# Five small moves in a four-layer block: where modulation products, a Silu, row copies and the halves of a gate sum go

## The diff under test

Five edits. Where a gap of four units takes two pairs of modulation products, the pairs go ahead of the third and the fourth unit instead of the second and the fourth. One pair moves from the first gap of a memory head turn to the last gap of the turn ahead of it. The gate's accumulator becomes two, for even and odd row blocks; a row block waits for the one two before it, and the sum over partitions adds both halves in PSUM. ScalarE's Silu of the gate chunk moves from step 2 of a group to step 1, in three of the four groups. VectorE makes the splits, and the rotations, of a unit ahead of the copy of modulation rows instead of behind it.

```diff
     out, n = [], len(units)
     places = [-(-(j + 1) * n // (pairs + 1)) for j in range(pairs)]
-    if pairs == 2 and n in (3, 4):
-        places = [1, 3]
+    if (n, pairs) == (3, 2):
+        places = [2, 3]
...
-                     + [(DIL, 0, (1, 3, 1, 1), (0, 1, 1, 1)), (DIL, 1, (1, 2, 1, 1), (0, 1, 1, 1)), (DIL, 2, (1, 2, 1, 1), (0, 1, 1, 0)),
-                        (MEM_OD, 0, (1, 1, 1, 1), (1, 1, 1, 1)), (MEM_OD, 1, (1, 2, 1, 0), (0, 0, 0, 0))],
+                     + [(DIL, 0, (1, 3, 1, 1), (0, 1, 1, 1)), (DIL, 1, (1, 2, 1, 1), (0, 1, 1, 1)), (DIL, 2, (1, 2, 1, 1), (0, 1, 1, 1)),
+                        (MEM_OD, 0, (1, 1, 1, 1), (0, 1, 1, 1)), (MEM_OD, 1, (1, 2, 1, 0), (0, 0, 0, 0))],
...
-        GACC = d_y[:, 3 * 1024:3 * 1024 + CHUNK]
+        GACC = d_y[:, 3 * 1024:4096].rearrange("p (b n) -> p b n", b=2)
...
                 for k in range(4):
-                    mm = pe.matmul(PS[:, 7, 2 * P + k:2 * P + k + 1], GACC[:, k * P:(k + 1) * P], SEL[:, 2:3], start=True, stop=True)
+                    for half in range(2):
+                        mm = pe.matmul(PS[:, 7, 2 * P + k:2 * P + k + 1], GACC[:, half, k * P:(k + 1) * P], SEL[:, 2:3],
+                                       start=(half == 0), stop=(half == 1))
                 mm.then_inc(s_gsum, 1)
...
-                    if s == 2:
+                    if s == 1:
                         take_chunk(i, 3, RG, 2, 0, silu=True)
...
                     U = POS[unit]
+                    lo_to(split_behind(U - 1))
+                    ropes_behind(*unit)
                     if U in ROWS_BY:
                         mod_rows(ROWS_BY[U])
-                    lo_to(split_behind(U - 1))
-                    ropes_behind(*unit)
...
-                    rows, by, acc = raw(U)[:, k % 2 * CHUNK:(k % 2 + 1) * CHUNK], CS[:, 2 * k:2 * k + 1], GACC
-                    if k == 0:
+                    rows, by, acc = raw(U)[:, k % 2 * CHUNK:(k % 2 + 1) * CHUNK], CS[:, 2 * k:2 * k + 1], GACC[:, k % 2, :]
+                    if k < 2:
                         ins = dve.tensor_scalar(acc, rows, by, None, ALU.mult)
                     else:
-                        dve.wait_ge(s_gm, i * 16 + k)
+                        dve.wait_ge(s_gm, i * 16 + (k - 1))
```

## The computation

```python
def second_block(x, c, ctx, c_ctx, mod_w, mod_b, norm_g, ...):
    sc, scc = jax.nn.silu(c), jax.nn.silu(c_ctx)
    for i in range(DEPTH):                       # DEPTH = 2
        shift, scale, gate = jnp.split(sc @ mod_w[i] + mod_b[i], 3, axis=-1)
        cshift, cscale, cgate = jnp.split(scc @ mod_w[i] + mod_b[i], 3, axis=-1)
        h_lat = rms_norm_2(x, norm_g[i]) * (1.0 + scale[:, None]) + shift[:, None]
        h_ctx = rms_norm_2(ctx, norm_g[i]) * (1.0 + cscale) + cshift
        ...                                      # i = 0: rglru_mixer, i = 1: diff_attn_mixer
        x = x + gate[:, None] * y_lat

def diff_attend(q, k, v, lam):
    s = jnp.einsum("bhcqd,bhckd->bhcqk", q, k).astype(jnp.float32)
    p = jax.nn.softmax(s, axis=-1)
    attn = p[:, :, 0] - lam * p[:, :, 1]
    return jnp.einsum("bhqk,bhkv->bhqv", attn.astype(v.dtype), v)

    # in diff_attn_mixer
    o = rms_norm_2(o, subln_g) * (1.0 - lam_init)
    return (o * jax.nn.silu(g)) @ w_out
```

## Where the time went without the edit

| what | value |
|---|---|
| median of 3 runs | 2507.64 us (2507.42 to 2507.87) |
| profiled execution, its own time | 2507.87 us |
| profiled execution, span | 2506.0 us |
| granted TensorE clock, mean | 0.999 |
| TensorE busy (PE) | 2475.9 us, 99% of the span |
| weight loads (PEld) | 1942.2 us, 78% |
| VectorE (DVE) busy | 1478.1 us, 59% |
| ScalarE (ACT) busy | 1178.3 us, 47% |
| TensorE idle at L1286 for ScalarE's copies of L1820 | 2.9 us in 5 waits, longest 0.7 us |

### Its profile

The page is one execution under the profiler, slowest core; times in us unless marked ns, Lnnn a source line. Parts: engine busy times, 40 slices in busy tenths (PEclk is TensorE's granted clock), DMA queues, the critical chain, the costliest instruction groups (busy, mean ns, idle before and its releaser), DMA issues.

```text
span 2506.0 us, 31492 instructions
## 1 busy us (share of the span) xinstructions
PE 2475.9 (99%) x11984; PEld 1942.2 (78%) x11984; DVE 1478.1 (59%) x1951; ACT 1178.3 (47%) x1741; POOL 266.1 (11%) x140
## 2 busy tenths in 40 slices
PE   8999999999999999999999999999999999999998
PEld 7887777777777677788877777788887887878877
DVE  6644445554545555566777767733746476665775
ACT  6644444643444444455655565624525334253463
POOL 0000000000000000002555555100300000000000
PEclk9999999999999999999999999999999999999999
DMA  7567777737787777765333333324434344354434
GB/s 276 172 207 259 254 255 249 234 98 234 238 272 249 231 266 252 245 229 154 94 96 92 96 92 92 118 91 135 136 109 152 126 128 148 114 153 128 126 105 148
DMA packets 278131, 429.43 MB, mean 171 GB/s; under 512 B 14566, under 2 KB 93180, under 8 KB 277116
## 3 DMA queue, kind: packets, MB, share of 16 engines
q1 hardware_dynamic: 276720, 422.35, 52.9%
q10 hardware_dynamic: 1292, 5.45, 0.5%
HBM read 425.64 MB, written 2.10 MB: 171 GB/s over the span
## 4 chain that ended last, share of the span: by engine, by line
PE 96%; DVE 2%; ACT 1%; issue 1%; DMA 0%; ACTq 0%; DVEq 0%; SPq 0%
PE ps L769 67%; PE ps L1157 13%; PE ps L842 3%; PE ps L1140 2%; PE ps L1268 1%; PE ps L920 1%; PE ps L947 1%; PE ps L1286 1%; PE ps L820 1%; PE ps L1112 1%; PE ps L853 1%; PE ps L932 1%; DMA ring<-in_att_w_in 0%; PE ps L897 0%; PE ps L1277 0%
## 5 line engine op out<-in xcount | busy, mean ns | idle before, releaser
L1415 ACT CAST ring_hi<-ring 128x1024 fp32r<-128x1024 f32 (+2 forms) x598 | 619.6, 1039 | 958.7 <-PE ps L769 535.1
L1939 DVE TENSOR_TENSOR ring_lo<-ring,ring_hi 128x1024 fp32r<-128x1024 f32 (+2 forms) x520 | 627.2, 1212 | 642.4 <-ACT ring_hi L1415 640.2
L769 PE MATMUL ps<-ring_hi,act_hi 128*128 128x512 f32 (+2 forms) x1272 | 512.8, 403 | 4.1 <-ACT proj L1494 2.0
L769 PE MATMUL ps<-ring_hi,act_lo 128*128 128x512 f32 (+2 forms) x1272 | 491.8, 387 | 0.0
L769 PE MATMUL ps<-ring_lo,act_hi 128*128 128x512 f32 (+2 forms) x1272 | 490.5, 386 | 0.0
L769 PE MATMUL ps<-ring_hi,features_hi 128*128 128x512 f32 x1152 | 457.7, 397 | 3.2 <-DVE features_lo L2704 2.2
L769 PE MATMUL ps<-ring_hi,features_lo 128*128 128x512 f32 x1152 | 449.2, 390 | 0.0
L769 PE MATMUL ps<-ring_lo,features_hi 128*128 128x512 f32 x1152 | 448.7, 389 | 0.0
L769 PEld LDWEIGHTS ps<-ring_hi,act_hi 128*128 128x128 f32 x1272 | 239.5, 188 | 107.1 <-issue 44.8
L769 PEld LDWEIGHTS ps<-ring_hi,act_lo 128*128 128x128 f32 x1272 | 239.4, 188 | 50.7
L769 PEld LDWEIGHTS ps<-ring_lo,act_hi 128*128 128x128 f32 x1272 | 240.1, 189 | 41.9
(11 more groups left out here) (276 smaller groups left out, 2454.3 us busy)
## 6 DMA issues: line engine op xcount, KB each, us to landing
ring<-in_mod_w SPq DMA_DIRECT2D x192, 512.0 KB, 4.8
ring<-in_att_w_in SPq DMA_DIRECT2D x128, 512.0 KB, 3.7
ring<-in_ev_w_in SPq DMA_DIRECT2D x104, 512.0 KB, 4.5
ring<-in_od_w_in SPq DMA_DIRECT2D x96, 512.0 KB, 4.6
ring<-in_lru_w_in SPq DMA_DIRECT2D x64, 512.0 KB, 4.1
ring<-in_ev_w_out SPq DMA_DIRECT2D x40, 512.0 KB, 4.8
ring<-in_lru_w_out SPq DMA_DIRECT2D x40, 512.0 KB, 3.7
ring<-in_od_w_out SPq DMA_DIRECT2D x36, 512.0 KB, 4.9
```

Source lines behind the costliest of these rows:

```text
L769: mm = pe.matmul(PS[:, bank, 0:n], a, w[:, k - k0, :], start=(k == k_first and j == 0), stop=(k == k_last and j == 2))
L1415: act.copy(high(U, n), raw(U, n)).then_inc(s_hi, 1)
L1939: dve.tensor_tensor(out=low(U, n), in0=raw(U, n), in1=high(U, n).bitcast(F32), op=ALU.subtract).then_inc(s_lo, 1)
```

## Forecast, written ahead of the run

The prediction took TensorE to bound the kernel, busy for 2475.9 of 2506.0 us. It summed +2.9 us for added matmuls and -2 us for splits to about +0.9 us, and forecast 2508.3 us, between 2503.5 and 2511.5.

## Timing with the edit

Change in run time: +0.52%.

The changed kernel takes 2521.02 us, median of 5 runs (2520.04 to 2523.21); the kernel before, run beside it, took 2507.64 us (median of 5 runs, 2507.42 to 2509.69). The ratio is 1.0052, 95% interval 1.0038 to 1.0067: slower by 13.4 us, or 0.5%. The profiled execution took 2520.05 us with a span of 2518.2 us, 12.2 us longer than the span before.

What follows compares the result with a forecast made beforehand.

Steps and rivals of the forecast that it cites:

- no change that counts: Whole kernel: time stays the same, chance 0.82, against 0.12 for faster and 0.06 for slower.
- The sum of +0.9 us: Whole kernel: +2.9 us for added matmuls less 2 us saved by the earlier splits, about +0.9 us.
- The splits ahead of the copy of the rows: VectorE's splits go ahead of the modulation row copy, so TensorE's weight loads wait less: 1 to 2 us saved.
- Moving pairs of products: TensorE's pairs of modulation products move but keep their number: 0, perhaps a microsecond saved.
- The 12 added matmuls of the gate's sums: TensorE's three gate column sums take eight matmuls each instead of four: about 2.9 us more.
- a few hundredths: VectorE not waiting between the gate's two halves: a few hundredths of a microsecond saved each.
- The Silu: ScalarE's gate Silu with two table loads, 3.65 us, fits a 4.21 us gap one step earlier: counted 0.
- The way to a slower end: ScalarE's Silu does not fit, Exp table reloaded behind the wait: three groups lose 1.3 us each, about 2514 us; chance 0.06.

## Looking back

### Why the prediction was wrong

The prediction was 2508.3 us, in a range of 2503.5 to 2511.5, with no change that counts as the likeliest case. Measured were 2521.02 us, slower by 13.4 us and 9.5 us above the range. (The sum of +0.9 us would have given 2508.5 us; the difference of 0.2 us has no part in the miss.)

**The main cause.** TensorE sums each chunk of modulation rows with a product that needs VectorE's copy of the rows. The change moved the copy behind two splits in VectorE's list, and at two of the 21 chunks it brought the last products and the sum together, so that no unit of other work stands between. TensorE then waited 1.9 us at one chunk, 0.8 and 2.2 us at two others, where it waited 0.0 us before, and behind both long waits a window of 10 us shows a granted clock of 0.83, 1.7 us lost each to a stretch at 1.2 GHz. With both parts undone and the rest of the change kept, the waits were gone and the kernel took 2511.71 us against 2508.31 us for the kernel before beside it. With only the copy put back ahead of the splits it took 2515.51 us, with only the products put back 2516.26 us, so each of the two parts costs time without the other (all nine runs with only the products put back lie above all eleven with both undone): by the medians 3.8 us for the places (2515.51 - 2511.71) and 4.6 us for the order of the copy (2516.26 - 2511.71). Together they make about 10 of the 13.4 us (13.4 - 3.4), more than the 8.4 us of the two singly: the wait at the first of the three chunks is 0.84 us with the places alone, 1.44 us with the order alone and 1.88 us with both. The other 3.4 us are what the gate's halves and the Silu's step cost together.

Step by step:

- *The splits ahead of the copy of the rows were to save 1 to 2 us.* This is the step that failed first. The prediction named VectorE's idle time at the copies, 13.4 us, and took one wait of 1.7 us among the weight loads, where 0.8 us is usual, for a split that comes too late. Nothing came back. That wait stood at a place where TensorE was busy at half clock, and it is there or not as the half clock is there or not, whatever the order of the copy; TensorE itself waited for splits 0.2 us in all, in the first 30 us. And the prediction did not ask who waits for the copy. VectorE's idle time did fall, to 4.8 us, but in its place TensorE waited 4.9 us for VectorE, and only that lies on the path: the order alone cost 4.6 us.
- *Moving pairs of products keeps their number, so it was to cost nothing, or save a microsecond.* This failed too; alone it cost 3.8 us. The number is the same, the distance is not: a chunk's sum stands ahead of the last unit before the next chunk's first pair, and a chunk's last pair moved later, or the next chunk's first pair moved earlier, takes away the unit that hid the copy. With the copy ahead of the splits one of these two chunks still waited 0.84 us; the other waited 1.61 us, since there the copy stands behind the end of a head turn in VectorE's list.
- *The clock was left out of the sum.* The trace of before already had one stretch at half clock: a wait of 2.0 us near 816 us, and then windows of 10 us at 0.92 and 0.91. The changed kernel had the same wait without it, and three stretches elsewhere, net two more at about 1.7 us each. Over all runs, the granted clocks on record give about 4 us more lost than before. The Trainium skill (TensorE: Matmul & The Clock Gate, Part 1: The HAM clock gate) states that the array's default state is throttled and that activity releases it. These traces agree that the lower level follows waits: the work behind the wait ran at a pitch of 0.43 us where it has 0.23, though not after every wait.
- *The 12 added matmuls of the gate's sums were to cost 2.9 us.* Right in kind, and a little less in size: 2.6 us more busy time, and 2.1 to 2.6 us over the three groups of heads that sum the gate, in the five traces that have the halves. With the gate's halves alone the kernel took 2512.72 us against 2508.31, so 4.4 us, more than the added matmuls; a lower mean clock over the runs, 0.9985 against 0.9990, makes up most of the rest. VectorE's row blocks follow each other at 0.66 us where it was 0.78, so 0.12 us is saved each and not a few hundredths, on an engine that does not set the end.
- *The Silu was to fit into its new gap and cost nothing.* Right: it ended, with both table loads, half a microsecond before the maxima came, and TensorE's waits for ScalarE's copies stayed at 2.9 us in 5 waits. With Silu and halves the kernel took 2511.71 us, with the halves alone 2512.72, and the intervals overlap.
- *The way to a slower end* that the prediction named was a Silu that does not fit. It ended slower by another way.

**What stays open.** A wait of the same length is followed by the half clock in one execution and not in another: the 2.0 us wait near 820 us in three of six traces, the 2.2 us wait near 2450 us in all five traces with the gate's halves and not in that of the kernel before. Whether the halves bring that last one about, or chance does, one trace of each cannot tell. The clocks of all runs, 0.9985 with the halves alone and 0.9987 with halves and Silu against 0.9990 before, lean towards the halves, but they do not show at which wait the clock fell. The runs of one kernel spread by 2.6 to 5.5 us, which is of the size of such stretches.

### What to carry to other kernels

Before an operation is moved behind others in an engine's list, look up who waits for its result, and how much work of the waiting engine stands between: idle time that vanishes from a slack engine may come back on the one that sets the end. When work is shifted along the list of a full engine, count the distance from each producer to its consumer, not the amount of work. A wait of TensorE is priced together with the granted clock of the windows behind it, which can cost as much again as the wait.

### What the runs showed of the hardware that was not expected

A single wait of 1.4 to 2.2 us in a stream that is otherwise 99% busy can be followed by a stretch at 1.2 GHz: behind 1.44 us with the pairs of modulation products back in their old places, behind 1.88 and 2.21 us in the changed kernel. The stretch can begin after TensorE is at work again. This is the kernel before, TensorE's timeline behind the wait of 1.99 us:

```profile
817.47 0.50 PE L769 MATMUL ps<-ring_hi,act_hi 128*128 128x512 f32 x1 [1.99 <-ACT proj L1494]
817.80 0.39 PE L769 MATMUL ps<-ring_lo,act_hi 128*128 128x512 f32 x1
...
818.61 0.63 PE L769 MATMUL ps<-ring_lo,act_hi 128*128 128x512 f32 x1
819.04 0.63 PE L769 MATMUL ps<-ring_hi,act_lo 128*128 128x512 f32 x1
```

Matmuls of 0.39 us go on for 0.8 us after the wait and then take 0.63 us each. It does not follow each time: a wait of 1.61 us, with the copy ahead of the splits and the pairs in their new places, had a clock of 1.00 behind it, and so had the wait of 1.71 us near 172 us in all six traces.
